# Strassen's scheme for the gate and up product of a decoder layer, and activations split later

### What is the reference?

```python
    x1 = x.astype(f32) + gate1 * (merged @ w_out.astype(f32))
    h2 = rms_norm(x1, norm2_g) * (1.0 + scale2) + shift2
    ff = (jax.nn.silu(h2 @ w_gate.astype(f32)) * (h2 @ w_up.astype(f32))) @ w_down.astype(f32)
    y = x1 + gate2 * ff
```

### What was edited?

The up phase takes the 22 column tiles in 11 pairs. A pair (two tiles of 128 columns), the contraction (two halves of 512) and the block's tokens (two halves of 256, or 272 in the last block) are a 2 by 2 by 2 block product, computed for gate and up by seven products of sums and differences (Strassen's scheme in Winograd's form) in place of eight. Each product has 4 contraction steps times 3 matmuls for gate and as many for up. The sums of weight blocks (four for a pair) and of token blocks (four for a block) are made by VectorE; the results are put together by accumulation in PSUM, with copies on ScalarE and six additions of 256 tokens for a pair on VectorE. Every factor of a product, so seven pieces for a pair in place of four, is split into hi and rest in the ring of four slots. Activations are kept whole; the down phase splits them as it goes, in the same ring, once for each half of the output columns. The normalized tokens are stored whole, and each block splits its seven token factors itself. The additions of the residual move from GpSimd to VectorE.

The core of the diff:

```diff
-        def h_rest(n):
-            r = rows(n)
-            dve.wait_ge(hT_hi, n + 1)
-            dve.tensor_tensor(h2T[n % 2][:, 1, :, 0:r], by_k(ps_h, r), h2T[n % 2][:, 0, :, 0:r].bitcast(F32), ALU.subtract).then_inc(hT_lo, 1)
...
+HALVES_W = (256, 256, 256, 256 + NS // 2)
+HALF_W = max(HALVES_W)
...
+NPAIRS = HC // 2
+PRODUCTS = 7
...
+PAIR_RAWS = 4
+RAWS = 8
+SLOTS = 4
+BLOCK_RAWS = PAIR_RAWS * NPAIRS + 2 * HALF_PIECES
+BLOCK_SLOTS = PRODUCTS * NPAIRS + 4 * HALF_PIECES
+A21, A22, A11, A12 = range(4)
+B11, B21, T1, T2, T3, T4, B22 = range(7)
...
+    X_FROM = ((0, 0), (1, 0), (0, 1), (0, 0), (0, 1), (1, 0), (1, 1))
...
+        def multiplied(b, n, p, j):
+            g, s, w = b * NPAIRS + n, slot_of(b, n, p), HALVES_W[b]
+            role = "AEDAAAD"[p]
+            place = pair_bank(b, n, role, j)
+            if j == 0:
+                pe.wait_ge(w_lo, s + 1)
+                if n == 0:
+                    pe.wait_ge(x_lo_made, 7 * b + p + 1)
+            if p < 3:
+                bank_ready(place)
+            elif p < 6:
+                pe.wait_ge(copied, 6 * g + 2 * (p - 3) + j + 1)
+            else:
+                pe.wait_ge(added_up, 6 * g + 3 + j)
+            for k in range(KT // 2):
+                for x, (y, z) in enumerate(((0, 0), (0, 1), (1, 0))):
+                    mm = pe.matmul(ps[place % 8][:, 0:w], ws[s % SLOTS][:, y, j * 512 + k * 128:j * 512 + (k + 1) * 128], x_half(b, p, z)[:, k],
+                                   start=(p < 3 and k == 0 and x == 0), stop=(k == KT // 2 - 1 and x == 2), skip_group_check=p > 2)
+            mm.then_inc(made, 1)
...
-            for x, (a, y) in enumerate(((0, 0), (0, 1), (1, 0))):
-                mm = pe.matmul(ps[down_bank(b, h, j)][:, :], aT[:, a, k, at:at + 128], ws[p % SPLIT][:, y, (k % 2) * 512:(k % 2 + 1) * 512],
+            s = slot_of_piece(b, h, k // 2)
+            at = (k % 2) * 512
+            for x, (y, z) in enumerate(((0, 0), (0, 1), (1, 0))):
...
-                for j, k in ([(j, k) for k in range(KT) for j in range(2)] if by_slice else [(j, k) for j in range(2) for k in range(KT)]):
...
-                        mm = pe.matmul(ps[up_bank(b, u, j)][:, 0:c1 - c0], ws[p % SPLIT][:, a, k * 128:(k + 1) * 128], h2[:, y, k, c0:c1],
-                                       start=(k == 0 and x == 0), stop=(k == KT - 1 and x == 2))
...
+            for n in range(NPAIRS):
+                for p in range(PRODUCTS):
...
+                        multiplied(b, n, p, j)
...
+    def slot_source(s):
+        b, i = divmod(s, BLOCK_SLOTS)
+        if i < PRODUCTS * NPAIRS:
+            n, p = divmod(i, PRODUCTS)
+            if p == 2:
+                return s1[:, :], None, 4 * (b * NPAIRS + n) + 1
+            r = raw_of(b, n, (A11, A12, None, A11, A21, A22, A12)[p])
+            return raws[r % RAWS], r if p in (0, 1, 5) else None, 4 * (b * NPAIRS + n) + {3: 3, 4: 2, 6: 4}.get(p, 0)
+        i, of_a = divmod(i - PRODUCTS * NPAIRS, 2)
+        h, q = divmod(i, HALF_PIECES)
+        if of_a:
+            return a[:, 2 * q:2 * q + 2, :].rearrange("p k n -> p (k n)"), None, 0
+        r = raw_of_piece(b, h, q)
+        return raws[r % RAWS], r, 0
...
+        def copy_out(b, n, p, j):
+            g, w = b * NPAIRS + n, HALVES_W[b]
+            i = (0, None, None, 1, 2)[p]
+            act.wait_ge(made, product_end(g, p, j))
+            if g:
+                act.wait_ge(added_up, 6 * (g - 1) + (1, 5, 3)[i] + j)
+            act.activation(us[:, j, i, 0:w], ps[pair_bank(b, n, "A", j) % 8][:, 0:w], ACT.Copy).then_inc(copied, 1)
...
+        def weight_sum(g, i):
+            b, n = divmod(g, NPAIRS)
+            w11, w12, w21, w22 = (raws[raw_of(b, n, x) % RAWS] for x in (A11, A12, A21, A22))
+            if i == 0:
+                raw_landed(dve, raw_of(b, n, A21))
+                raw_landed(dve, raw_of(b, n, A22))
+                out = dve.tensor_tensor(s1[:, :], w21, w22, ALU.add)
+            elif i == 1:
+                raw_landed(dve, raw_of(b, n, A11))
+                out = sub(w21, w11, w21)
+            elif i == 2:
+                dve.wait_ge(w_sum, 4 * g + 1)
+                out = sub(w11, s1[:, :], w11)
+            else:
+                dve.wait_ge(w_sum, 4 * g + 3)
+                out = sub(w12, w12, w11)
+            out.then_inc(w_sum, 1)
+
+        def fill_lo(s):
+            if s >= FB * BLOCK_SLOTS:
+                return
+            b, i = divmod(s, BLOCK_SLOTS)
+            dve.wait_ge(w_hi, s + 1)
+            sub(slot_half(s, 1), slot_source(s)[0], slot_half(s, 0).bitcast(F32)).then_inc(w_lo, 1)
+            if i < PRODUCTS * NPAIRS:
+                n, p = divmod(i, PRODUCTS)
+                g = b * NPAIRS + n
+                if p == 0 and g:
+                    weight_sum(g, 1)
+                if p == 1:
+                    weight_sum(g, 2)
+                if p == 2:
+                    weight_sum(g, 3)
+                if p == 5 and n + 1 < NPAIRS:
+                    weight_sum(g + 1, 0)
+            elif i == BLOCK_SLOTS - 1 and b + 1 < FB:
+                weight_sum((b + 1) * NPAIRS, 0)
+
+        def x_lo(b, i):
+            dve.wait_ge(x_hi_made, 7 * b + i + 1)
+            if i in (T1, T2, T3, T4):
+                dve.wait_ge(x_summed, 4 * b + {T1: 1, T2: 2, T4: 3, T3: 4}[i])
+            sub(x_half(b, i, 1), x_plain(b, i), x_half(b, i, 0).bitcast(F32)).then_inc(x_lo_made, 1)
+
...
+        def x_sum(b, i):
+            out, left, right = ((T1, T1, T2), (T2, B22, T1), (T4, T4, T2), (T3, B22, T3))[i]
+            for x in {0: (T1, T2), 1: (B22,), 2: (T4,), 3: (T3,)}[i]:
+                x_landed(dve, b, x)
+            if i in (1, 2):
+                dve.wait_ge(x_summed, 4 * b + i)
+            sub(x_plain(b, out), x_plain(b, left), x_plain(b, right)).then_inc(x_summed, 1)
+
...
+        def add_up(b, n, c, j):
+            g, w = b * NPAIRS + n, HALVES_W[b]
+            role, i = {C11: ("E", 0), C22: ("D", 2), C12: ("D", 1)}[c]
+            if c == C22:
+                dve.wait_ge(copied, 6 * g + 5 + j)
+            else:
+                dve.wait_ge(made, product_end(g, B21 if c == C11 else B22, j))
+                dve.wait_ge(copied, 6 * g + (1 if c == C11 else 3) + j)
+            if b and n == 0 and c == C11 and j == 1:
+                dve.wait_ge(added, tile_at(b - 1, 1, 3) + 1)
+            dst = (sl[:, c, 0:w], cu[:, min(c, 2), 0:w])[j]
+            dve.tensor_tensor(dst, ps[pair_bank(b, n, role, j) % 8][:, 0:w], us[:, j, i, 0:w], ALU.add).then_inc(added_up, 1)
...
+        def multiply(b, n, c):
+            g, w = b * NPAIRS + n, HALVES_W[b]
+            x, y = {C11: (0, 0), C12: (0, 1), C21: (1, 0), C22: (1, 1)}[c]
+            dve.wait_ge(silued, 4 * g + c + 1)
+            if c == C21:
+                dve.wait_ge(made, product_end(g, T4, 1))
+                up = ps[pair_bank(b, n, "A", 1) % 8][:, 0:w]
+            else:
+                dve.wait_ge(added_up, 6 * g + {C11: 2, C22: 4, C12: 6}[c])
+                up = cu[:, min(c, 2), 0:w]
+            op = dve.tensor_tensor(a[:, 2 * n + x, y * 256:(y + 1) * 256], sl[:, c, 0:256], up[:, 0:256], ALU.mult)
+            if b == FB - 1:
+                op = dve.tensor_tensor(a_s[:, 2 * n + x, y * (NS // 2):(y + 1) * (NS // 2)], sl[:, c, 256:w], up[:, 256:w], ALU.mult)
+            op.then_inc(product, 1)
 
...
+                for n in range(NPAIRS):
+                    for p in range(PRODUCTS):
+                        if p == 0 and n:
+                            multiply(b, n - 1, C12)
+                        if p == 2:
+                            multiply(b, n, C11)
+                        if p == 5:
+                            multiply(b, n, C22)
+                            multiply(b, n, C21)
+                        c = {1: C11, 4: C22, 6: C12}.get(p)
+                        if c is not None:
+                            for j in range(2):
+                                add_up(b, n, c, j)
+                        if b == 0 and n == 0:
+                            if p == 0:
+                                x_sum(0, 2)
+                                x_lo(0, T2)
+                            if p == 1:
+                                x_sum(0, 3)
+                                x_lo(0, T3)
+                            if p == 2:
+                                x_lo(0, T4)
+                            if p == 3:
+                                x_lo(0, B22)
+                        if b and n == 0 and p == 0:
+                            scaled(b - 1, 1, 2)
+                            scaled(b - 1, 1, 3)
+                        fill_lo(slot_of(b, n, p) + SLOTS)
+                        if b and n == 0 and p == 0:
+                            summed(b - 1, 1, 2)
...
+                    s = slot_of_piece(b, h, q) + SLOTS
+                    fill_lo(s)
+                    fill_lo(s + 1)
...
+                    if b + 1 < FB and X_AT < i < X_AT + 10:
```

(195 more changed lines are left out.)

383 lines of the change are left out of this document (152 added, 231 removed).

### What does the profiler show before the change?

The page is one execution under the profiler, slowest core; times in us unless marked ns, Lnnn a source line. Parts: engine busy times, 40 slices in busy tenths (PEclk is TensorE's granted clock), DMA queues, the critical chain, the costliest instruction groups (busy, mean ns, idle before and its releaser), DMA issues.

```text
span 2793.4 us, 40232 instructions
## 1 busy us (share of the span) xinstructions
PE 2731.1 (98%) x15909; PEld 2215.8 (79%) x15909; DVE 1356.0 (49%) x2784; ACT 999.8 (36%) x2062; POOL 417.7 (15%) x564
## 2 busy tenths in 40 slices
PE   6999999999999999999999999999999999999999
PEld 3678887777887778787888888888888888999976
DVE  6657885567666387774333223332233322333322
ACT  4122222347888466563222122222122221233311
POOL 2117786420002000000000110000100001100001
PEclk8999999999999999999999999999999999999999
DMA  8653334834525966558555546544456544554432
GB/s 324 203 186 117 128 124 168 295 117 126 150 83 187 414 235 227 166 187 277 162 151 164 174 143 191 171 151 161 126 181 196 167 168 128 175 151 144 129 103 81
DMA packets 328230, 484.15 MB, mean 173 GB/s; under 512 B 23698, under 2 KB 230802, under 8 KB 319459
## 3 DMA queue, kind: packets, MB, share of 16 engines
q1 hardware_dynamic: 306968, 355.90, 39.8%
q0 software_dynamic: 18624, 124.81, 12.8%
q10 hardware_dynamic: 2450, 0.87, 0.1%
HBM read 392.22 MB, written 155.89 MB: 196 GB/s over the span
## 4 chain that ended last, share of the span: by engine, by line
PE 74%; ACT 2%; DVE 1%; issue 1%; DMA 0%; DVEq 0%; ACTq 0%
PE f_ps L2715 35%; PE f_ps L2687 18%; PE c_ps_w L2168 6%; PE a_o_ps L406 2%; PE a_s_ps L377 2%; PE a_t_ps L388 2%; PE c_ps_glu L2143 2%; PE b_ps_t L1787 1%; ACT a_probs L444 1%; PE a_o_ps L414 1%; PE b_ps_s L1799 1%; PE b_ps_o L1824 1%; PE a_t_ps L357 1%; PE b_ps_p L1809 1%; PE c_ps_h L2180 0%
## 5 line engine op out<-in xcount | busy, mean ns | idle before, releaser
L2715 PE MATMUL f_ps<-f_h,f_ws 128*128 128x512 f32 (+1 forms) x5280 | 1002.1, 351 | 3.0 <-DMA f_h<-scratch_h2T 2.3
L2715 PEld LDWEIGHTS f_ps<-f_h,f_ws 128*128 128x128 f32 x5280 | 858.5, 188 | 145.7 <-DMA f_h<-scratch_h2T 3.9
L2813 DVE TENSOR_TENSOR f_ws<-raw,f_ws 128x1024 fp32r<-128x1024 f32 x264 | 316.8, 1228 | 379.7 <-ACT f_ws L2764 379.6
L2687 PE MATMUL f_ps<-f_ws,f_aT 128*128 128x512 f32 x2112 | 492.7, 394 | 0.5 <-DVE f_tmp L2823 0.5
L2687 PEld LDWEIGHTS f_ps<-f_ws,f_aT 128*128 128x128 f32 x2112 | 396.3, 188 | 100.5 <-issue 9.2
L2764 ACT ACTIVATE f_ws<-raw 128x1024 fp32r<-128x1024 f32 x264 | 268.4, 1049 | 393.9 <-PE f_ps L2687 374.8
L946 PE MATMUL p_out_ps<-p_w,p_hT 128*128 128x512 f32 x1620 | 379.8, 392 | 1.1 <-DVE p_qk L1222 1.1
L946 PEld LDWEIGHTS p_out_ps<-p_w,p_hT 128*128 128x128 f32 x1620 | 301.0, 188 | 73.2 <-issue 11.6
L2842 DVE TENSOR_TENSOR f_tmp<-f_sl,f_ps 128x512 f32<-128x512 f32 (+1 forms) x110 | 64.7, 588 | 549.6 <-PE f_ps L2715 548.7
L2794 ACT ACTIVATE f_aT<-f_tmp 128x512 fp32r<-128x512 f32 (+1 forms) x110 | 60.3, 549 | 433.7 <-DVE f_tmp L2842 433.7
L444 ACT ACTIVATE a_probs<-a_probs,a_o 128x256 f32<-128x256 f32 (+1 forms) x384 | 171.1, 451 | 0.8 <-DVE a_o L487 0.8
(11 more groups left out here) (355 smaller groups left out, 2933.5 us busy)
## 6 DMA issues: line engine op xcount, KB each, us to landing
raw<-in_w_gate_dram SPq DMA_DIRECT2D x88, 512.0 KB, 4.2
raw<-in_w_up_dram SPq DMA_DIRECT2D x88, 512.0 KB, 5.2
raw<-in_w_down_dram SPq DMA_DIRECT2D x88, 512.0 KB, 4.2
out_dram<-in_cache_k_dram POOLq DMA_DIRECT2D x8, 4088.0 KB, 14.5
out_dram<-in_cache_v_dram POOLq DMA_DIRECT2D x8, 4088.0 KB, 14.4
p_ring<-in_w_ada_dram SPq DMA_DIRECT2D x32, 512.0 KB, 4.9
b_k<-in_cache_k_dram SPq DMA_DIRECT2D x16, 1024.0 KB
b_v<-in_cache_v_dram SPq DMA_DIRECT2D x16, 1024.0 KB
```

The lines of the kernel that those rows point to most:

```text
L2687: mm = pe.matmul(ps[down_bank(b, h, j)][:, :], aT[:, a, k, at:at + 128], ws[p % SPLIT][:, y, (k % 2) * 512:(k % 2 + 1) * 512], start=(k == ...
L2715: mm = pe.matmul(ps[up_bank(b, u, j)][:, 0:c1 - c0], ws[p % SPLIT][:, a, k * 128:(k + 1) * 128], h2[:, y, k, c0:c1], start=(k == 0 and x = ...
L2813: dve.tensor_tensor(ws[p % SPLIT][:, 1], raw[:, p % RAW], ws[p % SPLIT][:, 0].bitcast(F32), ALU.subtract).then_inc(w_lo, 1)
```

### How long did it take before?

| what | value |
|---|---|
| three timed executions | 2796.09, 2796.91 (median), 2798.44 us |
| span of the profiled execution | 2793.4 us |
| TensorE busy | 2731.1 us (98%) |
| VectorE busy | 1356.0 us (49%) |
| ScalarE busy | 999.8 us (36%) |
| up phase matmuls (L2715) | 5280, 1002.1 us busy |
| down phase matmuls (L2687) | 2112, 492.7 us busy |
| granted TensorE clock, mean | 0.992 of full speed |

### What happened to the run time?

The edit saved 3.7% of the run time.

The changed kernel takes 2692.03 us (median of 4 runs, 2690.58 to 2695.14) against 2796.5 us before in the same comparison: ratio 0.9627, 95% interval 0.9613 to 0.9640, 104.5 us less. The profiled execution took 2692.48 us, with a span of 2690.7 us.

A forecast was written before the change was run, and what follows sets the result against it. The prediction took TensorE to bound the kernel where the change acts: 2796.9 - 117 us of up-phase matmuls + 14 us of waits = 2694 us, put at 2698 us for slower weight loads, range 2675 to 2745 us.

The forecast's parts named there:

- The price of a matmul: Up phase: 118 ns estimated for 256 tokens, from a line through 231 ns (512) and 125 ns (272).
- VectorE's room: Up phase: VectorE's 16.7 us for a pair fits at 84% beside TensorE's 19.8 us.
- The strongest way to a slower kernel: VectorE's in-order chain with ScalarE stretches the pair from 22.8 to 25 us, ending near 2905 us; chance of slower 0.07.
- the fear: Up phase: if weight loads set the pace, 256 tokens cost 125 ns too and the saving is 78 us.
- the charge: 14 us for waits: the first pair, which also makes five token splits, and the changes of phase.
- the forecast's terms: Up phase: matmuls fall from 1002.1 to 885 us, a saving of 117 us, less 14 us for waits.
- the bare sum: Whole kernel: 2796.9 - 117 + 14 = 2694 us, before leaning to 2698 us for slower weight loads.

### Why was the prediction right, and what it did not see?

**The main cause.** The kernel got 104.5 us faster because TensorE, which bounds the feed-forward part, has less to do in the up phase: 7392 matmuls of 256 or 272 tokens, 894.8 us busy, in place of 5280 of 512 or 272, 1002.1 us. By the starts of the phases in TensorE's timeline, the four up phases take 99.4 us less, of 102.7 us by which the span fell. With the seventh product's matmuls made twice, so eight products' worth in the new arrangement (one block of each pair then holds another sum), the kernel took 2817.9 us, 126 us more than the changed kernel and 0.8% more than the kernel before, at 118.2 ns for each added matmul. The count of products is what moved the time.

**The price of a matmul: right, but partly by luck.** The forecast took 118 ns for 256 tokens from a straight line through 231 ns (512) and 125 ns (272), and 125 ns for 272. Measured were 118.3 ns in the steady up phase (119.3 over all, with the slow first pair), and 126.3 ns. But the 512 end of that line, and the 256 form itself, held something else: the pitch of the operands' rows, the distance in bytes from one row's start to the next. With rows of 512 tokens packed to 2048 bytes in place of 2176, the kernel before took 2773.4 us, ratio 0.992, its matmuls 226.7 ns; with rows of 256 packed to 1024 bytes in place of 1088, the changed kernel took 2701.7 us, ratio 0.9662, its matmuls 120.0 ns. With packed rows a matmul costs its columns at 2.4 GHz plus 13.3 ns in both forms (226.7 - 213.3, and 120.0 - 106.7). The forecast's 118 ns fits the layout that the change happens to have; with packed rows it would have been 2 ns short.

**So the gain splits in three,** by the ratios to the kernel before (in parts of 2796.5 us): 0.0080, 22 us, is what the old kernel's row pitch cost it and packing alone gives back; 0.9920 - 0.9662 = 0.0258, 72 us, is the change with packed rows on both sides; 0.9662 - 0.9627 = 0.0035, 10 us, is what the row pitch of 1088 bytes gives the changed kernel. By the intervals of the ratios, each share is good to some 4 to 6 us; for the last, the traces show 672.3 against 661.4 us of matmuls. The scheme by itself takes an eighth of the columns, (2,196,480 - 1,921,920) / 2.4 GHz = 114 us, and pays 2112 more matmuls at 13.3 ns, 28 us, and some 10 us of waits (next point): 76 us, near the 72 us measured.

**The waits.** The forecast charged 14 us for the first pair and the changes of phase. TensorE's idle time ahead of the up matmuls went from 3.0 to 13.0 us, 9.7 us of it in the first pair, where VectorE still normalizes the last rows and makes five token splits. Windows of the changed kernel there (length, busy us and instructions of PE, PEld, DVE, ACT and POOL, clock, DMA share, GB/s):

```profile
1286.30:1291.00 4.70, 0.04 (x2) 0.05 (x1) 4.67 (x6) 1.97 (x5) 0.00 (x0) 0.80 0.72 277
1291.00:1296.30 5.30, 5.30 (x26) 5.30 (x27) 5.08 (x6) 0.97 (x2) 0.00 (x0) 0.53 0.97 272
1296.30:1300.00 3.70, 3.70 (x32) 3.51 (x30) 2.79 (x3) 3.67 (x5) 0.00 (x0) 1.00 1.16 291
1300.00:1303.00 3.00, 0.01 (x1) 0.00 (x0) 3.00 (x4) 3.00 (x5) 0.03 (x1) 0.97 0.86 242
```

After TensorE stood still for 4.7 us with VectorE full, the next product's 24 matmuls ran mostly at 1.2 GHz (granted clock 0.53) and took 5.3 us, against 3.1 us for the same number at full clock right after. The wait cost half its length again, about 2 us. Later blocks wait 1.35 us each at most. With 10 us of added idle time and some 4 us of slower matmuls in the first block, the charge had the right size and the right place.

**VectorE's room: right.** Forecast were 16.7 us for a pair (its terms, 11 x 1.23 and 10 x 0.3, add up to 16.5); the trace shows 81.5% of 19.9 us, 16.2 us, since the short passes take 0.417 us, not 0.3, but following passes overlap a little. The strongest way to a slower kernel, a chain of VectorE and ScalarE that stretches the pair, did not happen: with two more passes of 1.22 us for a pair (VectorE at 94%) the kernel took 2696.0 us, some 5 us more by the ratios, within their intervals; with five more, 22.3 us for 19.9 us of TensorE, one run took 2788.1 us. The cliff lies between; by the sums it is three passes away (16.2 + 3 x 1.22 = 19.9 us, an estimate).

**Weight loads: the fear was unfounded.** The forecast held it possible that loading weights sets the pace, so that 256 tokens cost 125 ns like 272, and leaned 4 us to the slow side for it. The loads show as busy all the time in the 272 form, and in the 256 form too (100.00 of 100 us), and yet 256 tokens are cheaper than 272 by 8 ns. A full row of the weight loads was no sign that they set the pace.

**What no term held: the down phase.** The forecast let the change act in the up phase alone. But the down phase's matmuls, the same 2112, went from 492.7 to 483.5 us busy, because the activations are now read from the ring of split pieces, in rows 2048 bytes apart in place of 2176; the packed rows alone, in the kernel before, gave 485.2 us. That hid a miss of the same size. In the up phase, with its start 2.8 us later (2.0 us of that a wait for a token split), 96.6 us came off, where the forecast's terms make 117 - 14 = 103: its matmuls were put at 885 us and took 894.8, some 4 us of the difference in the first block. From the first down phase to the end of the kernel the down phases gave back 6.1 us, 7.4 less 1.3 near the end, where a new wait of 2.6 us for the sample rows' partial sums stands. The two misses of some 6 us cancel: that the bare sum, 2694 us, lay within 2 us of the measured 2692 is luck, that the up phase came within 7 us of its terms is not.

### What carries over to other kernels?

Where one engine is full without a gap, count its instructions at their measured price in both forms, and check only that the other engines' sums for the same unit of work stay below it: here an engine at 82% cost nothing, at 94% next to nothing, and where its sum was 12% over it cost all of the excess (one run, 96 us against 99 by the sums). Before a price is taken from a row, ask whether equal instructions cost the same elsewhere in the trace: in this kernel the 512 form ran at 226.7 to 232 ns depending on addresses alone, and repacking rows would have brought a fifth of this large change's gain without it. Splitting products into smaller matmuls pays a fixed price for each (13 ns here), so an eighth fewer columns is not an eighth less time.

### What did the runs show of the hardware?

- With nothing but a row pitch changed from 2176 to 2048 bytes, fp32r matmuls of 512 columns went from an uneven 224 to 241 ns to an even 226.7 ns, whether the repacked operand was the moving one (up phase) or the stationary one (down phase). For 256 columns the pitch of 1088 bytes, with uneven starts, was the better one, 118.3 against 120.0 ns. Packed is not the same as even: in the last block of the changed kernel, rows of 272 tokens fill their 1088 bytes, and the starts vary from 120 to 130 ns (126.1 in the mean, 12.8 beside the columns). What it is about where a row starts, and why the sign turns, was not tried.
- The Trainium skill's "TensorE: Matmul & The Clock Gate", section "Back-to-back issue gap", gives 262 cycles for an isolated gap at 256 columns and 518 at 512, and a measured sustained 131 ns at 512. Here packed rows gave 120.0 ns and 226.7 ns, 288 and 544 cycles at 2.4 GHz: the two differ by the 256 columns, as on the page, but the constant is 32 cycles, not 6. No matmul of 512 columns over a stationary operand of 128x128 came near 131 ns: the shortest distance from one start to the next is 224 ns in the kernel before, and in the one after.
- At 1.2 GHz the extra disappears: in the kernel with five more passes, matmuls of 256 columns at the lower clock mostly started 213 or 214 ns apart, the columns alone (256 / 1.2 GHz = 213.3 ns), and so they did in the changed kernel with packed rows, at 120.0 ns at full clock. So the 13 ns at 2.4 GHz is not a fixed count of TensorE's cycles; what it is was not tried.
